# One tile product moved ahead of a pair of turnings, and one weight chunk split earlier with its low half on two engines

## The diff under test

The product of tile 4 of the first `R` chunk moves from behind the fourth query chunk's picked rows to before the third chunk's two turnings. The third `R` chunk's split and low half are placed directly behind the last product of the second `R` chunk, and `SHARED` now begins with that chunk.

```diff
-SHARED = CHUNK_NO[("Q", 5)]
+SHARED = CHUNK_NO[("R", 2)]
...
     product(("sm", "Q", 3))
     product(("Q", 3, T_OWN))
+    tile("R", 0, 4)
     tl += [("pt", 2, 0), ("pt", 2, 1)]
     product(("Q", 3, T_MINE))
     tl += [("split", CHUNK_NO[("A", 0)]), ("qr", 3), ("low", CHUNK_NO[("A", 0)])]
     for k in range(2):
         later(3, ("pt", 3, k))
-    chunk("R", 0, (4, 5, 6))
+    chunk("R", 0, (5, 6))
     split_later(("R", 1))
     chunk("A", 0)
     split_later(("Q", 4))
     chunk("R", 1)
-    split_later(("R", 2))
+    split_now(CHUNK_NO[("R", 2)])
     queries(4)
     split_later(("Q", 5))
```

## What the kernel has to compute

```python
h = rms_norm(x, norm1)
z = h @ w_in                       # 1024 x 4168: q, k, v, gate of retention; q, k, v of attention; indexer
q_r, k_r, v_r, g_r = ...           # 4 retention heads of 128, q and k rotated
q_a, k_a, v_a = ...                # 8 attention heads of 64, q and k rotated
q_i, k_i, w_i = ...                # indexer: scores choose the 256 keys that a query attends over
o_r, s_new = retention_chunkwise(q_r, k_r, v_r, s0, 64)
y_a = sparse_attend(q_a, k_all, v_all, q_i, ki_all, w_i, pos, topk)
x = x + concat(retention_output(o_r, g_r), y_a) @ w_out
x = x + square(relu(rms_norm(x, norm2) @ w_up)) @ w_down
y = rms_norm(x, norm_final)
```

## Where the time went without the edit

| | before |
|---|---|
| median of 3 runs | 573.83 us |
| profiled execution | 573.21 us |
| its span, slowest core (of 564.6 to 571.4) | 571.4 us |
| TensorE matmuls busy | 507.0 us (89%) |
| VectorE, ScalarE, GpSimd busy | 247.3, 215.3, 215.5 us |
| mean granted TensorE clock, slowest core | 0.940 |

### Its profile

The page is one execution under the profiler, slowest core; times in us unless marked ns, Lnnn a source line. Parts: engine busy times, 40 slices in busy tenths (PEclk is TensorE's granted clock), DMA queues, the critical chain, the costliest instruction groups (busy, mean ns, idle before and its releaser), DMA issues.

```text
span 571.4 us, 10336 instructions; the slowest of 8 cores (564.6 to 571.4 us)
## 1 busy us (share of the span) xinstructions
PE 507.0 (89%) x3982; PEld 461.3 (81%) x3982; DVE 247.3 (43%) x590; ACT 215.3 (38%) x492; POOL 215.5 (38%) x362
## 2 busy tenths in 40 slices
PE   3547989799999599899889999999699999999994
PEld 2344967699989399699669979999588999999994
DVE  2374576999999515334433343125445111000002
ACT  3527567344342425534573574325333110100002
POOL 0452162897886763757625553223200000000000
PEclk9866988979999889999998999999688999999998
DMA  8967302202020230221240130071397999985000
GB/s 239 315 184 250 117 1 76 75 2 75 0 88 2 73 111 2 75 79 47 87 149 1 42 95 2 3 237 48 99 311 285 267 335 372 296 281 200 1 1 38
DMA packets 17392, 70.87 MB, mean 124 GB/s; under 512 B 3856, under 2 KB 6808, under 8 KB 10688
## 3 DMA queue, kind: packets, MB, share of 16 engines
q1 hardware_dynamic: 17344, 70.22, 37.9%
HBM read 68.44 MB, written 1.76 MB: 123 GB/s over the span
## 4 chain that ended last, share of the span: by engine, by line
PE 70%; POOL 8%; ACT 7%; DVE 6%; issue 4%; DMA 4%; SPq 1%; ACTq 0%; POOLq 0%; DVEq 0%
PE psum L1292 30%; PE psum L1281 21%; POOL w_split L1236 3%; PE psum L1313 3%; DMA idx_score<-in_xT_other 3%; PE psum L1366 3%; PE psum L1570 2%; PE psum L1471 2%; PE psum L1504 2%; ACT w_split L981 1%; PE psum L1415 1%; PE psum L1447 1%; DVE x_split L1741 1%; DVE w_split L1747 1%; DMA x_in_more<-in_xT_other 1%
## 5 line engine op out<-in xcount | busy, mean ns | idle before, releaser
L1292 PE MATMUL psum<-w_split,x_split 128*128 128x256 f32 x1344 | 183.2, 294 | 0.2
L1292 PEld LDWEIGHTS psum<-w_split,x_split 128*128 128x128 f32 x1344 | 172.7, 196 | 1.9 <-ACT att_qT L981 0.7
L1236 POOL TENSOR_TENSOR w_split<-w_raw,w_split 128x256 fp32r<-128x256 f32 x76 | 59.8, 820 | 30.9 <-ACT w_split L981 30.5
L981 ACT ACTIVATE z_tiles<-psum,rms 128x256 f32<-128x256 f32 (+1 forms) x64 | 30.3, 474 | 107.9 <-PE psum L1292 95.2
L805 POOL TENSOR_TENSOR rope_tmp<-z_tiles,sin 128x128 f32<-128x128 f32 (+1 forms) x64 | 31.0, 485 | 97.4 <-ACT z_tiles L981 96.2
L1281 PE MATMUL psum<-h,w_late 128*128 128x132 f32 x512 | 62.3, 283 | 0.0
L1281 PEld LDWEIGHTS psum<-h,w_late 128*128 128x128 f32 x512 | 61.1, 192 | 0.0
L1292 PE MATMUL psum<-w_split,own_split 128*128 128x256 f32 x336 | 48.0, 302 | 12.2 <-POOL w_split L1236 6.9
L1281 PE MATMUL psum<-u,w_late 128*128 128x132 f32 x512 | 57.8, 276 | 0.0
L1281 PEld LDWEIGHTS psum<-u,w_late 128*128 128x128 f32 x512 | 57.7, 190 | 0.0
L1292 PEld LDWEIGHTS psum<-w_split,own_split 128*128 128x128 f32 x336 | 45.0, 205 | 13.6 <-issue 13.6
(11 more groups left out here) (230 smaller groups left out, 765.5 us busy)
## 6 DMA issues: line engine op xcount, KB each, us to landing
w_late<-in_w_chunks SPq DMA_DIRECT2D x36, 1024.0 KB, 9.8
w_raw<-in_w_chunks SPq DMA_DIRECT2D x15, 1024.0 KB, 5.8
x_in_more<-in_xT_other SPq DMA_DIRECT2D x5, 512.0 KB, 10.4
heads_out<-in_x_other SPq DMA_DIRECT2D x4, 512.0 KB, 7.0
x_rows<-in_x_other SPq DMA_DIRECT2D x3, 512.0 KB, 7.4
w_raw_more<-in_w_chunks SPq DMA_DIRECT2D x1, 1024.0 KB, 14.7
idx_score<-in_xT_other SPq DMA_DIRECT2D x2, 512.0 KB, 11.5
z_tiles<-in_cache_kT SPq DMA_DIRECT2D x4, 256.0 KB, 2.7
```

What stands on the lines that cost most here:

```text
L981: return act.activation(out, in_, ACT.Copy, scale=scale)
L1236: ins = pool.tensor_tensor(lo, raw(c)[:, i, 0:w], hi.bitcast(F32), ALU.subtract)
L1292: ins = pe.matmul(ps[0:r, bank, 0:w], tile_split(t, a, k), halves[:, b, k, 0:w], start=q == 0, stop=q == len(passes) - 1)
```

## On the chip

New time over old: 0.988, so faster.

| | before | after |
|---|---|---|
| median | 573.43 us (4 runs) | 566.08 us (4 runs, 565.61 to 567.22) |
| ratio, with its 95% interval | | 0.988 (0.9859 to 0.9902) |
| profiled spans of the eight cores | 564.6 to 571.4 us, mean 568.7 | 561.0 to 563.6 us, mean 562.3 |
| mean granted TensorE clock of a core | 0.940 to 0.954 | 0.951 to 0.960 |

The kernel is 1.2% faster: by 6.4 us in the mean span of the two profiles, and by 7.0 us in the medians of the executions that can be compared (573.03 and 566.08 us).

The account below looks back on a forecast made before the run. TensorE, 89% busy, was taken to bound the kernel. Gains of 5.4 and 1.3 us (6.7 us) less 1.2 us for the tile gave net 5.5 us off about 573 us: 567.5 us, range 562.5 to 572.5 us.

Parts of the forecast that it names:

- The shorter wait: Third retention chunk: low half ready near 193.8 us instead of 199.2, so TensorE's 6.90 us idle stretch shrinks by 5.4 us.
- its account of how the kernel could end slower: Gap before first attention chunk costs 4 us of slow clock, VectorE and GpSimd slow each other at third chunk: 575 us.
- The clock behind the wait: Third retention chunk: the 13 matmuls behind the shortened idle stretch, 3.11 us instead of 1.82, get 1.3 us back.
- The moved tile: Fills 3.47 us of idle TensorE, opens some 6 us before first attention chunk: 1.2 us lost (1 gained to 3 lost).
- The two terms of the split part: Third retention chunk: 5.4 us from the shorter idle stretch plus 1.3 us from faster matmuls behind it, 6.7 us together.

Follow-up runs that it names:

- the pair that was run again: Changed kernel and the same kernel with the tile taken back, rerun on one chip: 566.3 us (ratio 0.9891) and 566.8 us (0.9903), before 572.9 us.

## Looking back

### Why the prediction was right, and which of its sums were not

**The main cause.** The gain is that of the third retention chunk's weights. Ahead of its first tile TensorE waited 6.90 us for the low half, which GpSimd subtracted alone and late; with the split placed directly behind the previous chunk and the low half on two engines it waited 1.89 us. With that part alone, in a pair on one chip, the kernel took 566.8 us and with both parts 566.3, against 572.9 before; the mean spans were 562.1, 561.9 and 567.6 us.

**The shorter wait, said to be worth 5.4 us.** Right in mechanism and near in size. The prediction had the copy into the high half run at 186.6 under the last rotation, GpSimd free at 190.3 and the low half ready near 193.8. The trace after has the copy at 187.21, GpSimd's subtraction from 190.15 to 193.80, and 5.0 us off the wait. GpSimd's four blocks took 3.65 us and not the 3.2 us that the prediction had as half of 6.48: one took 1.60 us while VectorE subtracted beside it, the other three 0.73 us each. The 6.48 us held one such block too (1.71 us), so half of them was no price of four. The prediction named this slowing only in its account of how the kernel could end slower, and not in its sum. VectorE took its half at 189.83 and was done at 191.14, where the prediction had it free only at 191.55; that half decided nothing. On the eight cores the stretch from the second retention chunk's sample rows up to that tile fell from 42.0 to 37.5 us, by 4.5 us, since a new wait of 0.45 us for ScalarE stands ahead of the one that shrank.

**The clock behind the wait, said to give back 1.3 us on the next matmuls.** This step failed: the clock fell behind the shorter wait as before, and what came back came 100 us later, in a stretch that the prediction did not speak of. That it is about the same size is luck. On seven of eight cores a wait cut to 1.89 us did not keep the clock up. In the windows after the change (columns: span, busy time and count of PE, PEld, DVE, ACT and POOL, then the granted clock, the DMA share and GB/s):

```profile
190.00:192.00 2.00, 1.55 (x19) 0.71 (x18) 1.15 (x1) 1.40 (x5) 1.92 (x3) 1.00 0.41 172
192.00:194.00 2.00, 0.11 (x5) 0.09 (x1) 0.00 (x0) 1.89 (x2) 1.79 (x3) 1.00 0.00 0
194.00:196.00 2.00, 2.00 (x12) 2.00 (x13) 1.22 (x1) 0.29 (x1) 0.00 (x0) 0.68 0.25 70
196.00:198.00 2.00, 2.00 (x11) 2.00 (x11) 0.00 (x0) 0.00 (x0) 0.00 (x0) 0.50 0.96 303
```

The granted clock falls to 0.50 just after the tile starts at 193.94 us (0.68 is the mean of the two levels in the first slice); TensorE had been only partly busy from 190 to 194 us (1.55 and 0.11 us of 2). The tile's 24 matmuls took 4.72 us, against 4.82 before, where the same 24 at the full clock take 3.2 us (on one core they did, 3.19 us; the 1.3 us of the prediction counted 13 of the 24). The gain came 100 us later: 7 of 8 cores lost 1.4 to 1.5 us at 300 us before, and 1 of 8 after. On the core where the tile ran at the full clock after the change (3.19 us), the later stretch was the slow one (36.4 us); on the one core where it was not slow before, the tile's matmuls were slower (5.67 us). Take the tile's stretch, from the third retention chunk's sample rows to the sixth query chunk's and with the wait in it, and the later stretch together: the sum is nearly the same on every core of one kernel (39.3 + 36.4 and 40.5 + 35.0 us before, 34.3 + 34.9 and 32.8 + 36.4 us after). The sums differ by 6.5 us, 5.0 us of wait and 1.5 us of slow clock, and the slow piece that is left falls here or there. What TensorE does just ahead of the later place does not decide it: before the change it was busy for 0.94 of 2 us there on a core where the clock then fell, and for 0.77 of 2 us on the core where it stayed up. That the two places are linked is read from this exchange over the cores; no run moved one alone, and why a piece goes in one kernel and not in another stays open. The Trainium skill, "TensorE: Matmul & The Clock Gate", section "What's actually happening", has the clock released by recent activity of the engine, which fits the fall behind the partly busy stretch here.

**The moved tile, said to lose 1.2 us.** The prediction had it fill a wait of 3.47 us ahead of the third query chunk's turnings and open one of some 6 us ahead of the first attention chunk. That was right: the first wait fell to 1.16 us, and TensorE stood idle 5.08 us at the second, with slow matmuls behind it. The failed term is the loss: beside the early, shared split it measured nothing, 561.9 us in the mean span with the tile and 562.1 without. The slow clock is not added but moved. Windows before the change, from 112 us:

```profile
112.00:118.00 6.00, 5.00 (x24) 3.95 (x25) 5.79 (x16) 5.11 (x11) 4.92 (x7) 0.68 0.01 3
118.00:124.00 6.00, 6.00 (x42) 6.00 (x41) 5.76 (x18) 1.42 (x4) 5.39 (x9) 0.75 0.01 1
```

and after it, from 124 us:

```profile
124.00:130.00 6.00, 2.18 (x10) 2.18 (x11) 5.75 (x17) 2.83 (x8) 4.28 (x9) 0.71 0.52 173
130.00:136.00 6.00, 6.00 (x40) 6.00 (x40) 5.75 (x19) 2.73 (x4) 3.57 (x6) 0.73 0.01 3
```

Before, the clock was 0.68 and 0.75 from 112 to 124 us, where it cost next to nothing, since TensorE had to wait all the same, on this core 0.32 us, on three others less and on the remaining four 1.6 to 2.0 us, ahead of the attention chunk's sample rows:

```profile
128.82 1.07 PE L1341 MATMUL psum<-w_raw,x_sample_cols 128*32 128x256 f32 x16 [0.32 <-ACT z_tiles L981]
```

ScalarE was late there because it waited for a rotation on GpSimd, behind the subtraction until 126.4. After, the clock is 0.71 and 0.73 from 124 to 136 us, and the first attention tile takes 5.7 us instead of 3.2. The stretch over the whole place, from the fourth query chunk's sample rows to the second retention chunk's, took 52.1 to 53.7 us on the cores before, and 52.1 to 53.9 after. So the tile gains nothing, for the reason that was given, and beside the early split it loses nothing that shows. Without that split, its one comparable execution has a mean span of 568.6 us against 567.7 before, 0.9 us more; whether that loss is real stays open.

**The total.** 567.5 us was predicted, 5.5 us off 573; measured were 566.1 us, 7.0 us off by the medians, and 5.8 us in the mean span of the pair that was run again (567.6 to 561.9). The two terms of the split part were 5.4 + 1.3 = 6.7 and came as 4.5 + 1.6 in the mean over the cores, the second in another place; against the medians the 1.2 us taken off for the tile were the main error.

**Each part of the split by itself.** With only the place of the split moved the kernel took 570.0 us, and with only the low half shared 570.5 us, against 572.9: each cuts the wait to 5.35 us only. The sharing alone meets the next chunk's subtraction on VectorE, and four blocks on GpSimd took 4.80 us instead of 2.9; with the early place alone two of eight blocks were long, and the eight took 7.23 us. A forecast of each part from its own durations overrated both (2.5 and 3.2 us off the wait, where 1.55 came), because it left this contention out.

### What to carry to other kernels

Where the slowest engine waits for a chain over two helpers, start the chain sooner and halve its last link in one change, and judge the two together: each alone left 5.35 of 6.90 us of the wait, both left 1.89. Work that is moved into an idle stretch gains nothing while another engine's chain sets when the next product can start; look for where the idle time comes back. Take the price of a slow clock from all places of the trace at once, since here shortening one wait removed the slow piece of a stretch 100 us behind it on most cores and kept the one next to it. A duration that was measured beside a busy neighbour is no price for half the work: look for the one long instruction in it.

### What the hardware showed unexpectedly

- **GpSimd beside VectorE.** A GpSimd subtraction of 128 x 256 f32 values takes 0.73 us, also beside the selection's compares on VectorE, and 1.59 to 1.77 us when a VectorE subtraction of 128 x 1024 f32 runs beside it; VectorE's own takes 1.22 us alone and 1.23 to 1.66 us there. The rotations of 128 x 128 f32 on GpSimd ahead of the third retention chunk's split are slowed too: 0.46 us each at 183.75 us before the change, and 1.32 us each at 187.55 and 188.96 us, beside VectorE instructions of the selection that read two large operands and take 1.31 and 1.36 us. The Trainium skill, "GPSIMD Engine Reference", section "1. Specifications", has GpSimd's SBUF interfaces shared with VectorE and names VectorE instructions with two SBUF inputs as a case of contention; the subtraction is one, and this case's trace agrees, with 0.9 to 1.0 us more for GpSimd's instruction and 0 to 0.4 us more for VectorE's.
- **The clock after a short wait.** It fell from 1.00 to 0.50 on seven of eight cores after a stretch with 1.89 us of full idleness at its end (TensorE 1.66 us busy of 4), and stayed at 1.00 on the eighth, whose wait was as long. Before the change it fell on all eight during the 6.90 us of waiting.
- **One core beside another.** The eight cores run the same program, and before the change the stretch from the fourth query chunk's sample rows to the second retention chunk's took about 52.2 us on four of them and 53.6 us on the other four; which cores are the quick ones differs from run to run.
